# Sums of squares of an RMSNorm: sixteen products by ones on TensorE, or a VectorE reduction and one product

**Profiler page.** One profiled execution on the slowest core, in us unless ns is written; L12 is line 12 of the kernel. 1 busy time (PEld: TensorE's weight loads), 2 busy tenths in 40 slices (PEclk: granted clock), 3 DMA queues, 4 the chain that ended last, 5 costly groups with the idle time before them and its releaser, 6 DMA issues.

```text
span 3697.4 us, 49910 instructions
## 1 busy us (share of the span) xinstructions
PE 3109.4 (84%) x17550; PEld 2080.7 (56%) x17550; DVE 1774.6 (48%) x4188; ACT 613.5 (17%) x1631; POOL 788.1 (21%) x891
## 2 busy tenths in 40 slices
PE   8998999999998999999999999888655666665564
PEld 7766777777776699998888887555300000000000
DVE  2397656665665200017333333468944444444444
ACT  1001222222222100001111111121211111111211
POOL 1000111211121000001222222233333333333332
PEclk9999999999999999999999999888755555555555
DMA  5434333333332688877999999999999999999997
GB/s 196 144 124 142 120 120 121 122 119 120 121 126 82 229 285 294 293 243 286 420 418 419 417 419 417 412 408 417 365 416 418 418 418 415 418 417 415 413 417 295
DMA packets 203478, 1096.05 MB, mean 296 GB/s; under 512 B 27360, under 2 KB 69216, under 8 KB 75952
## 3 DMA queue, kind: packets, MB, share of 16 engines
q0 software_dynamic: 92160, 671.13, 44.2%
q1 hardware_dynamic: 104096, 401.31, 30.2%
q10 hardware_dynamic: 7120, 22.22, 1.5%
HBM read 1062.88 MB, written 31.70 MB: 296 GB/s over the span
## 4 chain that ended last, share of the span: by engine, by line
PE 44%; DMA 28%; DVE 16%; issue 8%; POOL 2%; ACT 2%; DVEq 0%; SPq 0%; ACTq 0%; POOLq 0%
PE psum L519 27%; DMA branches<-in_peer_u,idx 22%; PE psum L605 7%; DMA ring<-in_peer_u,idx 4%; DVE branches L1431 2%; PE psum L974 2%; DVE branches L1929 2%; DVE branches L1534 2%; PE psum L684 1%; PE psum L675 1%; DVE ring L1929 1%; PE psum L681 1%; DVE rs L1642 1%; POOL ring L2017 1%; PE psum L349 1%
## 5 line engine op out<-in xcount | busy, mean ns | idle before, releaser
L1929 DVE CUSTOM_DVE_ANT_0 ring<-ring,psum 128x1024 f32<-128x1024 f32 x480 | 566.7, 1218 | 624.5 <-DMA ring<-in_peer_u,idx 575.7
L519 PE MATMUL psum<-hT,ring 128*128 128x128 f32 (+2 forms) x4800 | 801.6, 328 | 19.3 <-DMA ring<-in_w_glu 9.0
L519 PEld LDWEIGHTS psum<-hT,ring 128*128 128x128 f32 x4800 | 718.4, 195 | 94.5 <-issue 22.4
L957 PE MATMUL psum<-shared,selb 24*128 24x512 bf16 x1280 | 300.9, 520 | 451.8 <-DVE dots L1929 448.7
L957 PEld LDWEIGHTS psum<-shared,selb 24*128 24x128 bf16 x1280 | 56.1, 96 | 1017.1 <-DVE dots L1929 926.2
L605 PE MATMUL psum<-hT,ring 128*128 128x320 f32 x2112 | 621.6, 436 | 1.0 <-issue 1.0
L605 PEld LDWEIGHTS psum<-hT,ring 128*128 128x128 f32 x2112 | 381.8, 191 | 142.0 <-issue 18.4
L1291 ACT ACTIVATE ge<-dots 128x1 f32<-128x1 f32 x320 | 94.4, 295 | 1512.8 <-DVE dots L1929 1512.8
L1929 DVE CUSTOM_DVE_ANT_0 branches<-branches,psum 128x1024 f32<-128x1024 f32 x160 | 188.9, 1218 | 242.1 <-DMA branches<-in_peer_u,idx 228.7
L519 PE MATMUL psum<-branches,ring 128*128 128x128 f32 (+1 forms) x2048 | 296.1, 303 | 0.0
L519 PEld LDWEIGHTS psum<-branches,ring 128*128 128x128 f32 x2048 | 286.7, 193 | 3.4 <-issue 3.4
(11 more groups left out here) (403 smaller groups left out, 2864.5 us busy)
## 6 DMA issues: line engine op xcount, KB each, us to landing
ring<-in_w_merge SPq DMA_DIRECT2D x160, 1024.0 KB, 5.5
ring<-in_w_head SPq DMA_DIRECT2D x64, 1024.0 KB, 4.8
ring<-in_w_outp SPq DMA_DIRECT2D x32, 1024.0 KB, 7.0
ring<-in_w_pq SPq DMA_DIRECT2D x32, 1024.0 KB, 8.7
ring<-in_w_att SPq DMA_DIRECT2D x24, 1024.0 KB, 6.0
ring<-in_w_mem SPq DMA_DIRECT2D x16, 1024.0 KB, 4.8
ring<-in_w_glu SPq DMA_DIRECT2D x16, 1024.0 KB, 6.0
out_qkv_out<-ring ACTq DMA_DIRECT2D x16, 520.5 KB
```

Of the source, the lines that this page charges most:

```text
L519: last = mat(out, ring[:, j, (k0 + kt) * P:(k0 + kt + 1) * P], src[:, kt, :], start=kt == 0, stop=kt == kts - 1)
L957: last = mat(ps[q][:, :], selb[32 * q:32 * q + 24, j, :], hb[32 * q:32 * q + 24, g_, :], start=True, stop=True)
L1929: v.tensor_tensor_reduce(out=u, in0=u, in1=x, scale=1.0, scalar=0.0, op0=ALU.mult, op1=ALU.add, accum_out=dots[:, g_, j, half_:half_ + 1]) ...
```

**Timings so far.**

- Median of three runs: 3699.09 us
- Profiled execution, its own time: 3699.25 us
- Its span: 3697.4 us
- TensorE matmul busy: 3109.4 us (84%)
- VectorE busy: 1774.6 us (48%)
- ScalarE busy: 613.5 us (17%)
- Mean granted TensorE clock: 0.840
- 14.26 to 141.50 us: TensorE / VectorE busy: 126.61 / 22.85 us of 127.24 us, clock 1.00

**Reference program.**

```python
def rms_norm(x, g):
    xf = x.astype(jnp.float32)
    xf = xf * lax.rsqrt(jnp.mean(xf * xf, axis=-1, keepdims=True) + NORM_EPS)
    return xf.astype(x.dtype) * g

def memory_kv(mem, norm_mem, w_mem_kv):
    b, m, _ = mem.shape
    kv = rms_norm(mem, norm_mem) @ w_mem_kv
    k, v = jnp.split(kv, 2, axis=-1)
    ...

def hybrid_layer(x, ...):
    h = rms_norm(x, norm_mix)
    proj = h @ w_in
    (glu_a, glu_g, qkv, z, a_raw, b_raw, xq,
     gate_conv, gate_dn, gate_xa) = jnp.split(proj, IN_SPLITS, axis=-1)
    ...   # convolution, delta rule and cross-attention branches, output projection
    x = x + peer_ffn(rms_norm(x, norm_ffn), ...)
    return x, ...
```

**Patch.** VectorE adds up the 16 feature blocks of the squares (a reduction along the block axis, into `mean` for the memory and into `rs` for x), and TensorE adds over the partitions with one product by ones each. The product for the memory stands after projection tile 1, the one for x after tile 7. ScalarE squares x after the first reduction, ahead of the root for the memory, and the normalisation of x stands after VectorE has taken tile 7 instead of tile 3.

```diff
@@ TensorE
             pe.wait_ge(consts_ready, 1)
-            pe.wait_ge(sq_ready, 3)
-            tile_sum(pe, ps[6][:, 0:MEM], hT[:, :, 0:MEM], KT).then_inc(ss_done, 1)
             for j in range(1, 4):
                 arrived("kv", j, 0)
                 project(ps[j][:, 0:MEM], j, mm[:, :, 0:MEM])
-                if j == 2:
+                if j == 1:
                     pe.wait_ge(sq_ready, 4)
-                    tile_sum(pe, ps[7][:, 0:TOKENS], hT, KT).then_inc(ss_done, 1)
-            with pe.Fori(1, 4) as i:
+                    mat(ps[6][:, 0:MEM], ones[:], mean[:, 0:MEM], start=True, stop=True).then_inc(ss_done, 1)
+
+            def kv_tiles(i):
                 for j in range(4):
                     arrived("kv", j, i)
                     project(ps[j][:, 0:MEM], j, mm[:, :, 0:MEM], free=((kv_free[j], i),))
+
+            kv_tiles(1)
+            pe.wait_ge(sq_ready, 6)
+            mat(ps[7][:, 0:TOKENS], ones[:], rs[:], start=True, stop=True).then_inc(ss_done, 1)
+            with pe.Fori(2, 4) as i:
+                kv_tiles(i)
@@ ScalarE
+            act.wait_ge(in_x, 16)
+            act.wait_ge(sq_ready, 4)
+            fn(hT[:, :, :], xT[:, :, :], ACT.Square).then_inc(sq_ready, 1)
             act.wait_ge(ms_ready, 1)
             fn(mean[:, 0:MEM], mean[:, 0:MEM], ACT.Sqrt).then_inc(rt_ready, 1)
-            act.wait_ge(in_x, 16)
-            act.wait_ge(ss_done, 1)
-            fn(hT[:, :, :], xT[:, :, :], ACT.Square).then_inc(sq_ready, 1)
             rooted(2, TOKENS)
@@ VectorE
+            v.tensor_reduce(mean[:, 0:MEM], hT[:, :, 0:MEM].rearrange("p k t -> p t k"), AX, ALU.add).then_inc(sq_ready, 1)
             dve.wait_ge(ss_done, 1)
             v.tensor_scalar(mean[:, 0:MEM], ps[6][:, 0:MEM], 1.0 / D, EPS, ALU.mult, ALU.add).then_inc(ms_ready, 1)
...
             for j in range(4):
                 take_kv(j, kmem[:, j, :]).then_inc(kv_free[j], 1)
-            finish_norm(2, xT, hT, C_MIX, TOKENS, 7)
+            dve.wait_ge(sq_ready, 5)
+            v.tensor_reduce(rs[:], hT[:, :, :].rearrange("p k t -> p t k"), AX, ALU.add).then_inc(sq_ready, 1)
             for j in range(4):
                 take_kv(4 + j, kmem[:, 4 + j, :]).then_inc(kv_free[j], 1)
+            finish_norm(2, xT, hT, C_MIX, TOKENS, 7)
```

**After the run.** Run time stayed within half a per cent, down by 0.44%.

The changed kernel takes 3683.65 us (median of five runs, 3682.53 to 3684.08); the kernel before, run beside it, takes 3699.09 us. The ratio is 0.9956, with a 95% interval of 0.9944 to 0.9968: faster by 15.4 us, and the interval runs from 12 to 21 us.

The account below looks back on a forecast made before the run. TensorE, back to back through sixteen projection tiles, was taken to bound the memory key/value stage. Removing 15.52 - 0.97 = 14.55 us there gave 3699.1 - 14.5 = 3684.6 us, range 3681 to 3690 us.

Parts of the forecast that it names:

- 14.55 us of TensorE's own work: Memory key/value stage: sums of 6.91 and 8.61 us become products of 0.43 and 0.54 us, freeing 14.55 us.
- VectorE's new work is off the path: Memory stage: reductions end near 21 us and start after 41 us; TensorE asks at about 26.6 and 68 us.
- 4.5 and 5.6 us for the reductions: VectorE, memory stage: estimates for 4096 and 5120 elements per partition, at 1.07 ns for each further element.
- the way to a slower kernel: First reduction, stepping 1 to 1.3 KB: lasts 29 us, holds TensorE 18.6 us, about 3703 us; chance of slower 0.03.
- All stages behind shift by the whole sum: Stages after the memory stage, released through finished tiles, all start earlier by the whole saving: 3699.1 - 14.5 = 3684.6 us.
- The rest of the timing: Memory stage: first reduction starts at 16.4 us, its product is due about 26.6 us, normalisation runs about 69 to 80 us.

**Why the prediction was right, and where its terms were off.**

The prediction was 3684.6 us with a range of 3681 to 3690 us; the measured time is 3683.65 us.

**The cause: 14.55 us of TensorE's own work left a stretch where TensorE sets the pace.** The prediction read the two sums of squares, 6.91 and 8.61 us, as pieces of an unbroken chain of TensorE work through the memory stage, and took them off except for one product each, 0.43 and 0.54 us. That held. With the sums kept on TensorE as sixteen products, but standing where the changed kernel has its single products and with x normalised as late as there, the kernel took 3696.72 us beside 3700.21 us of the kernel before (ratio 0.9996, 0.9987 to 1.0005): without the removal no gain can be told, and the first GLU product started at 141.87 us, against 141.78 us before and 130.21 us with the change. With the memory's sum alone put back on TensorE it took 3691.17 us, with that of x alone put back 3691.48 us, so each half carries part of the gain: 9.0 and 8.7 us remained where 8.07 and 6.48 us were expected.

**VectorE's new work is off the path: right, but its size was too low.** The prediction estimated 4.5 and 5.6 us for the reductions, from older ones at 1.07 ns an element. They took 7.18 and 8.94 us: these two sizes were wrong, and they enter the time only through the slack. When the reduction for x read neighbours instead of elements 1280 bytes apart it took 5.47 us, with source and size the same, so the step through memory is the reason. The prediction had named that step as the way to a slower kernel, at some 7 ns an element, a price that no run shows; it is 8.94 us over 5120 elements, 1.75 ns. It cost no time, because the reductions ended at 23.67 and 53.16 us and TensorE's products followed at 29.59 and 71.46 us. The first of these margins, 5.9 us, owed 2.86 us to a slow start of TensorE; in the kernel with the reduction for x done twice, which lacks that, it was 2.7 us. With the reduction for x done twice, 8.97 us more of VectorE, the kernel took 3682.14 us, beside 3683.65 us of the changed kernel. The Trainium skill's page "SBUF — State Buffer", section "Door 1: The DMA port swizzle (why `[64,N]` ≈ `[32,N]`)", says that an access which crosses to a new 16-byte line pays a penalty; the 8.94 against 5.47 us agree with that in kind.

**"All stages behind shift by the whole sum": right for the total, but in the profiled pair partly by luck.** There the first product of the GLU stage started only 11.57 us earlier. The 24 matmul records of the first projection tile from 14.38 us on took 8.31 us instead of 5.45 us, since TensorE came to its full clock only at 20.20 us, against 12.29 us in the kernel before. VectorE's reduction beside it is not the reason: the slow stretch was there at 14.38 us, before the reduction at 16.49 us, and it ended inside it; and in the kernel with the reduction for x done twice, twelve records of that tile took 2.86 us both ahead of the memory's reduction and beside it. Over the profiled kernels the 24 records took 5.45, 5.45, 6.96 and 8.31 us where they ran without a gap, and the full clock came at 12.29, 13.00, 17.61 and 20.20 us. Why it came so late in the last two is not shown.

The lead then grew to 15.1 us at the end, nearly all of it at three places where TensorE resumes after a wait. The first is in the delta-rule stage, where six matmul records of the same kind follow a wait. First the chain of the kernel before, then that of the changed kernel (start us, us, what):

```profile
1156.90 2.80 PE psum L605 x6
```

```profile
1144.82 1.62 PE psum L610 x6
```

The same two stretches, before and then after, with the granted clock in the third column from the right:

```profile
1156.90:1159.70 2.80, 2.80 (x8) 1.83 (x8) 0.56 (x1) 0.00 (x0) 1.67 (x3) 0.60 0.00 0
```

```profile
1144.82:1146.44 1.62, 1.62 (x8) 1.15 (x8) 0.56 (x1) 0.00 (x0) 1.62 (x3) 1.00 0.00 0
```

The clock was 0.60 of full before, mostly at the lower of its two levels (1.2 and 2.4 GHz), and 1.00 after: 1.18 us gained on work that the change does not touch. The second stands at 1289.03 us of the kernel before, 1276.11 us of the changed one: over the same records up to 1299.13 and 1284.68 us the lead grew from 12.92 to 14.45 us, with a mean clock of 0.83 and 0.91 in the 20 us around (1280 to 1300 and 1266 to 1286 us). At the third, 32 records of projection took 6.79 us from 1654.71 us on before and 6.07 us from 1640.25 us on after, with 0.87 and 0.91 in 40 us (1640 to 1680 and 1625 to 1665 us). The three make 3.4 of the 3.5 us; smaller steps either way elsewhere nearly cancel. That 2.98 us lost at the start and 3.5 us gained behind nearly cancel is luck of these two executions, which differ in when the full clock was granted; the kernel before alone ranged from 3696.04 to 3702.7 us over 27 runs. So 14.55 us is what the change removes, the measured 15.4 us (12 to 21) agrees with it, and nothing shows a second effect in the 0.9 us between them.

**The rest of the timing** came near to what was said: the first reduction began at 16.49 us (16.4 predicted); TensorE's first product by ones stood at 29.59 us (26.6), later by the first tile's 2.86 us and 0.12 us of a later start; the normalisation of x ran to 82.76 us (80), with its reader at 130.21 us.

**What to carry to other kernels.**

Where the chain of waits is one engine back to back, work moved off that engine is worth about its full length (here 14.55 us, measured 12 to 21), if the new place finishes before its result is asked for; compute that slack per piece (here 5.9 and 18.3 us, and only 2.7 us for the first where TensorE started fast), and place the product that needs the result late enough. A sum over many tiles by products with ones can be a plain sum on an idle engine with one product at the end. When pricing the new place, take a row with the same step through memory: a reduction at 1280-byte steps took 1.6 times as long as one over neighbours (8.94 and 5.47 us).

**What the runs showed of the hardware that was not expected.**

A float32 reduction of 5120 elements per partition on VectorE took 8.94 us when its elements lay 1280 bytes apart and 5.47 us when they were neighbours.

The same 24 matmul records of the first projection tile took 5.45, 6.96 or 8.31 us in different kernels, as the first record of full clock started at 12.29, 17.61 or 20.20 us; in each, eight slow records from 8.7 to 9.0 us on and a wait of 1.8 us had gone before. The granted-clock column read 1.00 while they ran at the slow rate, since it counts the time ahead of the first clock record as full: at the start of an execution the spacing of the records (0.43 us, then 0.22 us) tells the clock, and that column does not.
